# Memory keys and values of all four layers computed in the first front; y staged in the SwiGLU buffers, the next group's x loaded into its place

## The chip, the cores and the metric

The kernel runs on the 8 cores of one Trainium2 chip, each with its own part of the batch and the same program. Time is device microseconds (us) of the slowest core. A core has TensorE (PE, with its weight load PEld), VectorE (DVE), ScalarE (ACT), GpSimd (POOL, which here only issues the weight DMAs), SyncE (SP, which issues all other DMAs) and 16 DMA engines that serve all queues.

## The reference

Four layers of a streaming encoder. Each core has 2048 prompt columns and four sample streams of 64; memory tokens (256 per prompt stream) are the same input for every layer, so their keys and values depend on the layer's weights alone and not on x.

```python
for l in range(DEPTH):                       # DEPTH = 4, D_MODEL = 1024, D_FF = 2816
    mk, mv = split(rms_norm(mem_prompt, mem_norm_g[l]) @ w_mem_kv[l]); mk = rms_norm(mk, mk_norm_g)
    u = rms_norm(x, attn_norm_g) @ w_in      # q, k, v, conv inputs, mq
    mix = concat[rms_norm(window_attention), rms_norm(short_conv), rms_norm(memory_attention(mq, mk, mv))]
    h = x + mix @ w_out
    x = h + (silu(gate) * up) @ w_down       # gate, up = rms_norm(h) @ w_gate_up
```
Outputs are y (the last x) and the new caches, with mk and mv of every layer (`o_mk`, `o_mv`).

## The kernel before

A core's columns are cut in four groups g of T = 576 (512 prompt, 64 sample). 16 tasks t run the pairs (group, layer) in the order of `SEQ`: groups 0 and 1 alternate through layers 0 to 3 (t = 0 to 7), then groups 2 and 3 (t = 8 to 15). A task has a front (norm, input projection, attentions, convolution, output projection, second norm) and a dense part: 22 pairs `ug`/`uu` (gate and up, 16 matmuls each of 128x288) and 16 products `dn` of 22 matmuls, two of which make one chunk c of 128 rows of x. x is held as 4 tiles of 2 chunks for each of two groups at a time.

The order of every engine is written out by hand in four tables of stage names: `FIRST` (front of t = 0, with nothing beside it), `STEP` (dense part of s with the front of s + 1 mixed in), `STEP_LATE` (the same for s = 7 and 8, whose next front starts on a freshly loaded group) and `STEP_LAST` (dense part of t = 15). `ORDER` is the whole list; each engine walks it and does its part of every stage, strictly in that order, and waits on semaphores for the others.

Stages that the text names: `n1q`/`n1a` square x on ACT and add the squares on DVE (`sqt` has one buffer, so they alternate), `n1s` sums them on PE (`sqs`, L512), `n1r`, `n1x` scale x to `xa`. `n2q` to `n2x` do the same ahead of the dense part (`xf`). In the dense part `gc` (DVE) moves the gate out of PSUM to `gs0` or `gs1`, `se`, `sl`, `sr` (ACT) make its sigmoid in `sg0` or `sg1`, `mu` multiplies by up, `ac` (DVE) writes `act`. i mod 2 picks the buffer. `dd` (DVE) adds a `dn` product to x. PSUM has four tiles. `ou`/`oy` are the output projection and its addition to x.

Memory work of one layer: `mn` x8 (DVE, scaled memory `memn`, 128x256), `mk` x2 (PE 8 matmuls, ACT copy and square), `ml` x2 (PE 1 matmul, ACT Ln and Exp), `mx` x2 (DVE scale and cast, DMA of `o_mk`), `mv` (PE 16 matmuls, ACT two copies, DVE two casts, two DMAs of `o_mv`). Layer 0's stands in `FIRST`. Layers 1 to 3 come from the words in `STEP` where s is 1, 3 or 5. Their buffers are borrowed (`a_f`, `acc1`, `kf`, `yb`), so the raw memory is loaded again each time (`load_memory`, 4 DMAs of 256 KB).

Weights come through a ring of 8 buffers `w0` to `w7`: tile n is loaded when the last product of tile n - 8 has ended. Tiles 7 and 8 of a layer are those of `mk` and `mv`.

At the end of a group (dense parts of t = 6, 7, 14, 15), SP stores each tile of x to `yT` once its four `dd` are done. For t = 6 and 7 it then loads the next group's tile into the same buffer, when that tile's store has landed: p = 1 loads tile 0, p = 2 tile 1, p = 3 tiles 2 and 3. The first `n1q` of the next group waits for `ld_x`.

Of the kernel before, what the change touches and what calls it, by code (L numbers as in the profile page):

```python
# [44 lines left out]
n1q0 n1a0 n1q1 n1s0 n1a1 n1q2 n1a2 iu0 n1q3 n1a3 n1x0 n1r0 ie0 n1x1 n1x2 iu1 n1x3 hq0 ie1 hs0 hq1 n1x4 iu2 hs1 iu3 n1x5 hr0 ie2 hr1 n1x6 iu4  # L45
  n1x7 ie3 hx0 hq2 hs2 hq3 hr2 hx1 hs3 ie4 hx2 hq4 hr3 iu5 ie5 hs4 hr4 hx3 iu6 iu7 mq0 ie6 mq1 hx4 sc0 ie7 hq5 hq6 hs5 hr5 hs6 hx5 iu8 hr6
  mq2 mq3 ex0 hx6 ms0 pv0 iu9 da0 ie8 mn0 sc1 mn1 mn2 mn3 mr0 de0 mn4 mn5 mn6 ex1 mn7 ie9 mk0 mk1 nm0 ms1 pv1 da1 ml0 ml1 de1 iu10 mx0 ie10
  nm1 mv0 iu11 sc2 mx1 ie11 sc3 ex2 cv0 iu12 pv2 iu13 ex3 de2 pv3 de3 cv1 ie12 oq0 ie13 sc4 ex4 nm2 os0 oa0 sc5 nm3 ms4 pv4 or0 da4 ex5 ms5
  pv5 da5 de4 sc6 nm4 sc7 ox0 ex6 de5 nm5 de6 nm6 pv6 ex7 pv7 oq1 da7 os1 de7 os2 oq2 ou0 oa1 nm7 oa2 oq3 or1 ou1 oa3 ox1 or2 n2q0 ox2 oy0
  oy1 ou2 n2a0 oy2 ou3 n2q1 oy3 ou4 ou5 oy4 n2a1 oy5 ou6 oy6 n2q2 n2q3 ou7 n2a2 oy7 n2a3 n2x0 n2x1 n2s0 n2x2 n2x3 n2x4 n2r0 n2x5 n2x6 n2x7  # L50
# [135 lines left out]
def stage_order():  # L186
# [98 lines left out]
RS_AT, RS_OLD = ring(2, lambda st, t, i: int(st in ("hr", "or", "ml")))  # L285
# [69 lines left out]
def build_program():  # L355
# [30 lines left out]
    with ExitStack() as es:  # L386
# [99 lines left out]
        def tensor_program(e):  # L486
# [29 lines left out]
            for st, t, i in ORDER:  # L516
# [26 lines left out]
                elif st == "sc":  # L543
# [801 lines left out]
```

## Time and profile before

| | |
|---|---|
| time, median of 3 runs | 3178.81 us (3141.43 to 3266.07) |
| the profiled execution | 3141.58 us, its slowest core's span 3139.7 us |
| spans of the 8 cores | 3130.2 to 3139.7 us |
| PE | busy 3020.3 us, 96% |
| PEld | busy 2319.0 us, 74% |
| DVE | busy 2029.3 us, 65% |
| ACT | busy 1683.4 us, 54% |
| DMA queues, share of 16 engines | q0 (weights, from POOL) 76.8%, q1 (all of SP's) 3.1% |
| chain that ended last | PE 84%, DVE 8%, issue 4%, ACT 2%, DMA 2% |

The shares are means. The first 151 us, where nothing stands beside the front of t = 0, and the changes of group near 1499 and 1704 us are other stages than the dense rest.

### The profile page before, as it was taken

The page shows a single profiled execution, that of the slowest core. Times are in us where ns is not written, and L with a number is a line of the kernel's source. Part 1 is how long each engine was busy: PE and PEld are TensorE (multiplying, and loading weights), DVE is VectorE, ACT ScalarE, POOL GpSimd, SP SyncE. Part 2 cuts the span into 40 slices and gives each one's busy share as a digit, 9 for nine tenths or more (in the row PEclk, how much of TensorE's full clock was granted, in tenths as well). Part 3 has the DMA queues.
Part 4 walks back from the last instruction along what each step waited for, and adds up shares of the span by engine and source line. Part 5 has one row for each costly group of instructions (what it writes and reads, how often), then busy time and mean ns, then how long its engine had stood idle before and what let it go on. Part 6 is the DMA issues. An engine that isn't in the chain of part 4 may idle for free.

```text
span 3139.7 us, 69889 instructions; the slowest of 8 cores (3130.2 to 3139.7 us)
## 1 busy us (share of the span) xinstructions
PE 3020.3 (96%) x24501; PEld 2319.0 (74%) x24576; DVE 2029.3 (65%) x3386; ACT 1683.4 (54%) x2547; POOL 496.2 (16%) x908
## 2 busy tenths in 40 slices
PE   6599999999999999999898999999999999999999
PEld 3377877778777777877676777787777777777777
DVE  5666676666857667675565666667666685766653
ACT  5465563645646356472563735647364574635532
POOL 1011212112121111211111111121111212111111
PEclk9799999999999999999999999999999999999999
DMA  9486978869697796968869779696886968779696
GB/s 177 74 132 113 153 115 136 136 115 169 103 145 120 129 165 101 153 104 169 142 106 181 112 123 147 97 153 104 133 139 100 159 102 142 119 120 152 108 169 119
DMA packets 164784, 411.04 MB, mean 131 GB/s; under 512 B 48352, under 2 KB 56672, under 8 KB 164448
## 3 DMA queue, kind: packets, MB, share of 16 engines
q0 software_dynamic: 142464, 378.59, 76.8%
q1 hardware_dynamic: 21984, 27.97, 3.1%
q8 instruction: 211, 3.46, 0.4%
q14 instruction: 125, 1.02, 0.2%
HBM read 771.88 MB, written 14.20 MB: 250 GB/s over the span
## 4 chain that ended last, share of the span: by engine, by line
PE 84%; DVE 8%; issue 4%; ACT 2%; DMA 2%; DVEq 0%; ACTq 0%; SPq 0%
PE ps L506 56%; PE ps L657 22%; DVE yb L875 2%; PE ps L512 2%; DVE gs L1076 2%; PE ps L537 1%; DMA x<-xT 1%; PE ps L595 1%; DMA yT<-x 1%; PE ps L610 1%; DVE act L872 1%; ACT pT L796 1%; PE ps L558 1%; DVE a_f L872 1%; DVE gs L872 0%
## 5 line engine op out<-in xcount | busy, mean ns | idle before, releaser
L506 PE MATMUL ps<-xf,w 128*128 128x288 bf16 x11264 | 1449.1, 287 | 20.5 <-DVE gs L1076 8.2
L506 PEld LDWEIGHTS ps<-xf,w 128*128 128x128 bf16 x11264 | 1092.6, 98 | 360.7 <-issue 82.2
L506 PE MATMUL ps<-xa,w 128*128 128x288 bf16 x5376 | 699.0, 288 | 12.7 <-DVE xa L875 9.7
L657 PE MATMUL ps<-act,w 128*128 128x288 bf16 x5632 | 709.6, 286 | 1.2 <-DVE act L872 1.1
L657 PEld LDWEIGHTS ps<-act,w 128*128 128x128 bf16 x5632 | 549.7, 98 | 142.7 <-issue 4.6
L506 PEld LDWEIGHTS ps<-xa,w 128*128 128x128 bf16 x5376 | 528.3, 98 | 153.6 <-issue 17.5
L1120 POOL DMA_DIRECT2D w<-WA x536 | 285.7, 535 | 1620.9 <-PE ps L506 1228.9
L1076 DVE TENSOR_SCALAR gs<-ps 128x576 f32<-128x576 f32 x352 | 266.1, 756 | 210.8 <-PE ps L506 196.1
L826 ACT ACTIVATE sg<-gs 128x576 f32<-128x576 f32 x352 | 238.7, 678 | 289.9 <-DVE gs L1076 287.4
L869 DVE TENSOR_TENSOR x<-ps,x 128x288 f32<-128x288 f32 (+1 forms) x384 | 205.1, 553 | 269.8 <-PE ps L506 144.2
L872 DVE TENSOR_TENSOR gs<-ps,gs 128x576 f32<-128x576 f32 x352 | 265.9, 755 | 140.5 <-ACT sg L826 95.8
L734 ACT ACTIVATE sqt<-x 128x1152 f32<-128x1152 f32 x64 | 74.5, 1163 | 427.0 <-DVE x L869 363.2
L872 DVE TENSOR_TENSOR act<-gs,sg 128x576 bf16<-128x576 f32 x352 | 264.7, 753 | 53.3 <-ACT sg L832 50.3
L1122 POOL DMA_DIRECT2D w<-WD x256 | 135.5, 531 | 998.2 <-PE ps L506 703.3
L829 ACT ACTIVATE sg<-sg 128x576 f32<-128x576 f32 x352 | 238.0, 680 | 22.1 <-ACT sg L826 1.1
L832 ACT ACTIVATE sg<-sg 128x576 f32<-128x576 f32 x352 | 237.5, 678 | 16.9
L796 ACT ACTIVATE pT<-ps 128x1024 bf16<-128x1024 f32 (+1 forms) x192 | 181.6, 998 | 95.4 <-PE ps L558 93.4
L869 DVE TENSOR_TENSOR acc<-acc,sqt 128x576 f32<-128x576 f32 x176 | 133.0, 756 | 99.8 <-ACT sqt L734 42.3
L724 ACT ACTIVATE sqt<-x 128x1152 f32<-128x1152 f32 x64 | 74.3, 1162 | 181.6 <-DVE x L869 68.1
L709 ACT ACTIVATE rs<-ps 128x576 f32<-128x576 f32 x160 | 103.4, 646 | 122.7 <-PE ps L512 122.6
L875 DVE SCALAR_TENSOR_TENSOR xf<-x,gtab_sb,rsn 128x576 bf16<-128x576 f32 x128 | 99.6, 811 | 46.9 <-ACT rsn L711 46.9
L875 DVE SCALAR_TENSOR_TENSOR uq<-uq,gtab_sb,rs 128x576 bf16<-128x576 bf16 x96 | 78.2, 814 | 73.9 <-ACT rs L711 73.6
(117 smaller groups left out, 1961.8 us busy)
## 6 DMA issues: line engine op xcount, KB each, us to landing
w<-WA POOLq DMA_DIRECT2D x536, 512.0 KB, 9.7
w<-WD POOLq DMA_DIRECT2D x256, 352.0 KB, 5.6
x<-xT SPq DMA_DIRECT2D x16, 576.0 KB, 12.5
yT<-x SPq DMA_DIRECT2D x16, 576.0 KB, 9.7
a_f<-memT SPq DMA_DIRECT2D x16, 256.0 KB, 9.8
mkcTs<-mkcT POOLq DMA_DIRECT2D x16, 128.0 KB, 10.4
vall<-mvc POOLq DMA_DIRECT2D x64, 32.0 KB, 8.6
o_mv<-kf SPq DMA_DIRECT2D x8, 128.0 KB, 14.5
```

Source lines behind the costliest of these rows:

```text
L506: ins = e.matmul(u[:, 512 * si:512 * si + H], w[:, k, co:co + 128], src[:, k, H * si:H * si + H], start=n == 0, stop=n == len(ks) - 1)
L657: ins = e.matmul(u_dn[:, 512 * si:512 * si + H], w[:, k, :], act[:, 11 * hf + k, H * si:H * si + H], start=hf == 0 and k == 0, stop=hf == ...
L796: e.activation(out=out[:, k0:2, :], in_=halves(us[h][:], 512)[:, k0:2, :], func=AF.Exp, scale=0.125).then_inc(sems["act_ex"], 1)
L826: e.activation(out=sg[i % 2][:], in_=gs[i % 2][:], func=AF.Exp, scale=-1.0).then_inc(sems["act_se"], 1)
L829: e.activation(out=sg[i % 2][:], in_=sg[i % 2][:], func=AF.Ln, bias=1.0).then_inc(sems["act_sl"], 1)
L832: e.activation(out=sg[i % 2][:], in_=sg[i % 2][:], func=AF.Exp, scale=-1.0).then_inc(sems["act_sr"], 1)
L869: e.tensor_tensor(out=out, in0=a, in1=b, op=ALU.add).then_inc(sems[name], 1)
L872: e.tensor_tensor(out=out, in0=a, in1=b, op=ALU.mult).then_inc(sems[name], 1)
L875: e.scalar_tensor_tensor(out=out, in0=a, scalar=s, in1=b, op0=ALU.mult, op1=op1).then_inc(sems[name], 1)
L1076: e.tensor_scalar(out=halves(gs[i % 2][:]), in0=halves(U[U_AT["ug", t, i][0]][:]), scalar1=-40.0, scalar2=None, op0=ALU.max).then_inc(sems ...
L1120: e.dma_start(out=wb[n % NW][:], in_=WA[l, i]).then_inc(ld_w[n % NW], 16)
L1122: e.dma_start(out=wb[n % NW][:, 0:1408], in_=WD[l, i % 2, i // 2]).then_inc(ld_w[n % NW], 16)
```

## The change

1. The words `mn`, `mk`, `ml`, `mx`, `mv` leave `STEP`; `FIRST` is a new order of the same front that has the memory stages of all four layers in it (i runs over layers: `mn` 0 to 31, `mk`, `ml`, `mx` 0 to 7, `mv` 0 to 3). Raw memory and the scaled memory of each layer lie in `act`, mk and its output in `gs`, mv in `sg`, the scale in `xf`. The memory is loaded once.
2. In the last layer `dd` adds out of place into `gs0`, `gs1`, `sg0`, `sg1` (chunk c in buffer c mod 4). SP handles single chunks: after chunk c's second `dd` it issues the load of the next group's chunk c into x, then the store of chunk c from the stage buffer. All transfers of x and y are of 128x576 instead of 128x1152. The first two `gc` and `se` of the next dense part (t = 7, 8, 15) wait for the stores of chunks 4, 5, 6 and 7.

```diff
-MEMORY = ("mn", "mk", "ml", "mx", "mv")
-            elif st in MEMORY:
-                if s in (1, 3, 5):
-                    yield st, s + 1, i
...
+        mraw = act[:].rearrange("p j t -> p (j t)").bitcast(F32)[:, 0:2048]
+        memn = [act[:].rearrange("p j t -> p (j t)")[:, 4096 + 2048 * l:6144 + 2048 * l] for l in range(L)]
+        mkf = [[gs[l % 2][:, 256 * i:256 * i + 256] for i in range(2)] for l in range(L)]
+        ystage = [gs[0], gs[1], sg[0], sg[1]]
...
                 elif st == "se":
+                    if i < 2 and t and SEQ[t - 1][1] == L - 1:
+                        e.wait_ge(st_y[2 + i], 32 * (SEQ[t - 1][0] + 1))
...
                 elif st == "gc":
+                    if i < 2 and t and SEQ[t - 1][1] == L - 1:
+                        e.wait_ge(st_y[i], 32 * (SEQ[t - 1][0] + 1))
...
                 elif st == "dd":
+                    c = i // 2
+                    old = xc(t, c)[:, H * (i % 2):H * (i % 2) + H]
+                    if l < L - 1:
+                        new = old
+                    else:
+                        new = ystage[c % 4][:, H * (i % 2):H * (i % 2) + H]
...
+                        elif i % 2 == 0 and c > 3:
+                            e.wait_ge(st_y[c % 4], 16 * (2 * g + 1))
...
-                elif st == "ox" and i == 2 and t in (1, 3, 5):
-                    e.wait_ge(*done("dve_ox", t, i))
-                    load_memory()
...
-                elif st == "dd" and l == L - 1 and i % 4 == 3:
-                    p = i // 4
+                elif st == "dd" and l == L - 1 and i % 2 == 1:
+                    c = i // 2
                     e.wait_ge(*done("dve_dd", t, i))
-                    e.dma_start(out=yT[g, p], in_=x[g % 2][p][:].rearrange("p a t -> p (a t)")).then_inc(st_y[g % 2][p], 16)
                     if g < 2:
-                        for k in ((), (0,), (1,), (2, 3))[p]:
-                            e.wait_ge(st_y[g][k], 16)
-                            load_x(g + 2, k)
+                        load_x(g + 2, c)
+                    e.dma_start(out=yT[g, c // 2][:, T * (c % 2):T * (c % 2) + T], in_=ystage[c % 4][:]).then_inc(st_y[c % 4], 16)
```

PE at the end of the first front, before: L506 on `xa` is an `ou` product, L512 on `sqs` is `n2s`, L506 on `xf` the first gate and up products.

```order
L512 MATMUL ps1<-sqo,ones512 128x288 x2
L506 MATMUL ps2<-xa,w1 128x288 x16
L506 MATMUL ps0<-xa,w1 128x288 x16
L506 MATMUL ps3<-xa,w2 128x288 x16
L506 MATMUL ps1<-xa,w2 128x288 x16
L506 MATMUL ps2<-xa,w3 128x288 x16
L506 MATMUL ps0<-xa,w3 128x288 x16
L506 MATMUL ps3<-xa,w4 128x288 x16
L506 MATMUL ps1<-xa,w4 128x288 x16
L512 MATMUL ps2<-sqs,ones1024 128x288 x2
L506 MATMUL ps0<-xf,w5 128x288 x16
```

The same place now: L679 is `mk` (its source `act` is the scaled memory), L684 `ml`, L693 `mv`. The first rows here follow after `ou0`.

```order
L679 MATMUL ps1<-act,w4 128x256 x8
L509 MATMUL ps2<-xa,w3 128x288 x16
L684 MATMUL ps3<-sqh1,bd64 128x256
L693 MATMUL ps1<-w5,act 128x256 x16
L679 MATMUL ps3<-act,w4 128x256 x8
L509 MATMUL ps0<-xa,w6 128x288 x16
...
L679 MATMUL ps3<-act,w1 128x256 x8
L679 MATMUL ps0<-act,w1 128x256 x8
L684 MATMUL ps3<-sqh1,bd64 128x256
L693 MATMUL ps2<-w2,act 128x256 x16
L684 MATMUL ps1<-sqh0,bd64 128x256
L515 MATMUL ps0<-sqs,ones1024 128x288 x2
```

Between the first and the last `ou` product there are now 32 matmuls of `mk` and `mv`, and 34 more stand between the last `ou` and `n2s`; the rest of the moved work (layer 1) stands ahead of `ou0`.

SP at the end of group 1 (dense part of t = 7), before: `x10` to `x13` are the four tiles of the group.

```order
L1188 DMA yT<-x10 128x1152
L1188 DMA yT<-x11 128x1152
L1138 DMA x10<-xT 128x1152
L1188 DMA yT<-x12 128x1152
L1138 DMA x11<-xT 128x1152
L1188 DMA yT<-x13 128x1152
L1138 DMA x12<-xT 128x1152
L1138 DMA x13<-xT 128x1152
```

The same place now, its second half (chunks 4 to 7):

```order
L1156 DMA x12<-xT 128x576
L1205 DMA yT<-gs0 128x576
L1156 DMA x12<-xT 128x576
L1205 DMA yT<-gs1 128x576
L1156 DMA x13<-xT 128x576
L1205 DMA yT<-sg0 128x576
L1156 DMA x13<-xT 128x576
L1205 DMA yT<-sg1 128x576
```

Sixteen half-size transfers stand where eight whole ones stood, and each load stands ahead of the store of its chunk; no load waits for a store.

ACT at the start of the dense part of t = 7, which is the same in both kernels but for line numbers: L836, L839 and L842 are `se`, `sl` and `sr`, L729 is `n1q` of t = 8.

```order
L836 ACTIVATE sg0<-gs0 128x576
L839 ACTIVATE sg0<-sg0 128x576
L842 ACTIVATE sg0<-sg0 128x576
L729 ACTIVATE sqt<-x00 128x1152
L836 ACTIVATE sg1<-gs1 128x576
L839 ACTIVATE sg1<-sg1 128x576
L842 ACTIVATE sg1<-sg1 128x576
L836 ACTIVATE sg0<-gs0 128x576
L839 ACTIVATE sg0<-sg0 128x576
L729 ACTIVATE sqt<-x01 128x1152
L842 ACTIVATE sg0<-sg0 128x576
L729 ACTIVATE sqt<-x02 128x1152
```

Behind these rows comes the fourth `n1q`. What is new is not in the rows: the first L836 on `sg0` waits for the store of chunk 6, and the first on `sg1`, with three of the four `n1q` queued behind it, for the store of chunk 7.

## Rows read from the trace of the kernel before

**Rows 1.** Waits of PE, 200 to 3100 us: us in total, times, longest
```profile
PE ps L512 <- DVE sqs L869: 21.4, 2, 10.8
```
**Rows 2.** Timeline of PE, first gate product of a dense part: start, us, idle before
```profile
333.29 1.88 PE L506 MATMUL ps<-xf,w 128*128 128x288 bf16 x14
...
524.54 1.63 PE L506 MATMUL ps<-xf,w 128*128 128x288 bf16 x12
...
712.31 1.88 PE L506 MATMUL ps<-xf,w 128*128 128x288 bf16 x14
...
1470.47 1.76 PE L506 MATMUL ps<-xf,w 128*128 128x288 bf16 x13
...
1674.86 1.88 PE L506 MATMUL ps<-xf,w 128*128 128x288 bf16 x14
...
1879.36 1.88 PE L506 MATMUL ps<-xf,w 128*128 128x288 bf16 x14
```
**Rows 3.** Timeline of PE around the first stall at a change of group
```profile
1499.09 0.64 PE L512 MATMUL ps<-sqs,ones 128*128 128x288 bf16 x2 [10.82 <-DVE sqs L869]
1499.53 16.17 PE L506 MATMUL ps<-xf,w 128*128 128x288 bf16 x112
```
**Rows 4.** Windows: busy us (count) of PE, PEld, DVE, ACT, POOL; PEclk, DMA share, GB/s
```profile
1502.00:1504.00 2.00, 2.00 (x10) 1.29 (x9) 0.50 (x2) 1.29 (x2) 0.00 (x0) 0.50 1.11 182
1504.00:1506.00 2.00, 2.00 (x18) 1.54 (x16) 1.83 (x3) 0.00 (x0) 0.53 (x1) 0.95 1.01 156
```
**Rows 5.** The chain that ended last, 1440 to 1520 us: start, us, what
```profile
1471.27 12.38 DMA yT<-x
...
1483.71 12.14 DMA x<-xT
```
**Rows 6.** Timeline of ACT, the second `se` of the dense part of t = 7
```profile
1477.47 0.69 ACT L826 ACTIVATE sg<-gs 128x576 f32<-128x576 f32 x1 [0.63 <-DVE gs L1076]
```
**Rows 7.** Timeline of DVE: `dd8` and `dd9`, which end chunk 4
```profile
1454.32 1.12 DVE L869 TENSOR_TENSOR x<-ps,x 128x288 f32<-128x288 f32 x2 [2.01 <-PE ps L657]
```
**Rows 8.** The page, costliest groups: out<-in, count, busy us, mean ns, idle before
```profile
L869 DVE TENSOR_TENSOR acc<-acc,sqt 128x576 f32<-128x576 f32 x176 | 133.0, 756 | 99.8 <-ACT sqt L734 42.3
L724 ACT ACTIVATE sqt<-x 128x1152 f32<-128x1152 f32 x64 | 74.3, 1162 | 181.6 <-DVE x L869 68.1
```
**Rows 9.** One store to yT issued at 1463.1 us, issue to landing
```profile
DMA to landing us min/median/max: 11.0/11.0/11.0
```
**Rows 10.** DMA queues from 1468 to 1494 us: packets, MB, share of 16 engines
```profile
q0 software_dynamic: 734, 2.67, 64.5%
q1 hardware_dynamic: 706, 2.92, 36.5%
```
**Rows 11.** DMA queues from 298 to 304 us, q1 carrying the memory's loads
```profile
q0 software_dynamic: 218, 0.70, 74.6%
q1 hardware_dynamic: 231, 0.42, 27.2%
```
**Rows 12.** The last store to yT, issued at 3136.7 us, with q0 empty
```profile
DMA to landing us min/median/max: 2.8/2.8/2.8
```
**Rows 13.** DMA issues from 1440 to 1500 us: count, KB each, median us to landing
```profile
w<-WA POOLq DMA_DIRECT2D x12, 512.0 KB, 23.2
```
**Rows 14.** Windows of the end of the first front
```profile
82.00:110.00 28.00, 8.15 (x42) 2.31 (x42) 20.70 (x40) 17.49 (x29) 0.00 (x0) 0.60 0.43 85
110.00:133.00 23.00, 18.52 (x130) 13.58 (x130) 10.91 (x15) 4.65 (x4) 2.12 (x4) 0.87 0.50 85
```
**Rows 15.** Timeline of PE in the first front: last `ou`, `n2s`, first gate product
```profile
132.67 0.64 PE L512 MATMUL ps<-sqs,ones 128*128 128x288 bf16 x2 [4.35 <-DVE sqs L869]
...
141.00 7.46 PE L506 MATMUL ps<-xf,w 128*128 128x288 bf16 x41 [0.33 <-DVE xf L875]
```
**Rows 16.** Groups by shape, 340 to 460 us, with layer 1's memory work
```profile
L875 DVE SCALAR_TENSOR_TENSOR yb<-a_f,gtab_sb,mrstd 128x256 bf16<-128x256 f32 x8 | 3.6, 477 | 0.0
...
L1103 DVE CAST mkh<-a_f 128x256 bf16<-128x256 f32 x1 | 0.3, 296 | 0.1
```

More of the change, by code:

```diff
@@ L44 @@
 FIRST = """
[L45 to L50, printed above, removed]
+n1q0 n1q1 n1q2 n1a0 n1q3 n1s0 n1a1 iu0 n1a2 n1a3 iu1 n1r0 n1x0 n1x1 n1x2 ie0 hq0 ie1 hq1 hs0 iu2 n1x3 n1x4 hr0 hs1 ie2 iu3 hr1 n1x5 n1x6 hq2
+  ie3 iu4 hs2 n1x7 hq3 hx0 hs3 hr2 iu5 hq4 ie4 hr3 hs4 hr4 hx1 hx2 iu6 hx3 iu7 ie5 ie6 mq0 mq1 sc0 ie7 hx4 hq5 hq6 hs5 hr5 hs6 hr6 iu8 mq2
+  mq3 ex0 hx5 hx6 mr0 ie8 ms0 pv0 da0 mn0 mn1 mn2 de0 mn3 iu9 mn4 mn5 ie9 sc1 mn6 ex1 mn7 ms1 nm0 mk0 mk1 pv1 ml0 da1 de1 iu10 mx0 ml1 nm1
+  ie10 mv0 mx1 iu11 ie11 sc2 iu12 cv0 ex2 cv1 sc3 ex3 mn8 ie12 pv2 de2 de3 iu13 pv3 ie13 sc4 ex4 nm2 nm3 ms4 mn9 sc5 pv4 oq0 mn10 oa0 ex5
+  da4 ms5 mn11 mn12 mn13 os0 de4 mn14 pv5 or0 mn15 mk2 mk3 ml2 nm4 ml3 da5 sc6 mn16 mx2 ex6 sc7 ox0 de5 pv6 de6 nm5 ex7 nm6 pv7 da7 oq1 oa1
+  de7 nm7 mv1 os1 mn17 oq2 os2 oa2 ou0 oq3 mn18 oa3 or1 ox1 mn19 or2 ox2 mn20 mn21 mk4 mn22 mn23 mn24 ou1 ml4 oy0 mx3 oy1 mv2 mx4 mk5 ou2
+  oy2 n2q0 ml5 n2a0 ou3 mx5 n2q1 ou4 ou5 oy3 ou6 mn25 n2q2 ou7 mn26 mn27 oy4 n2a1 oy5 mn28 mn29 mn30 mn31 mk6 n2a2 oy6 oy7 n2q3 n2a3 mk7 mx6
+  mx7 ml6 mv3 ml7 n2x0 n2x1 n2s0 n2x2 n2x3 n2x4 n2r0 n2x5 n2x6 n2x7
 """
@@ L284 @@
 SQ_AT, SQ_OLD = ring(1, lambda st, t, i: int(st in ("n1q", "n2q", "oq")))
[L285 removed]
+RS_AT, RS_OLD = ring(2, lambda st, t, i: int(st in ("hr", "or")))
 RN_AT, RN_OLD = ring(1, lambda st, t, i: int(st in ("n1r", "n2r")))
@@ L916, in vector_program @@
                 elif st == "ie" and i == 4:
-                    if t in (1, 3, 5, 7):
-                        for kt in range(2):
-                            e.wait_ge(st_mv[kt], 16 * (l + 1))
                     e.wait_ge(*done("pe_iu", t, i))
@@ L1074, in vector_program @@
                         e.wait_ge(*done("dve_ac", t if i > 1 else t - 1, (i - 2) % NJ))
+                    else:
+                        for h in range(2):
+                            e.wait_ge(st_mk[i][h], 32)
+                    if i < 2 and t and SEQ[t - 1][1] == L - 1:
+                        e.wait_ge(st_y[i], 32 * (SEQ[t - 1][0] + 1))
                     e.wait_ge(*done("pe_ug", t, i))
@@ L1144, in sync_program @@
             e.dma_start(out=gtab[:], in_=gtab_in).then_inc(ld_gtab, 16)
-            for i in range(4):
-                load_x(0, i)
+            for c in range(8):
+                load_x(0, c)
             load_memory()
@@ L1152, in sync_program @@
                     e.wait_ge(*done("pe_iu", t, i))
-                    for k in range(4):
-                        load_x(1, k)
+                    for c in range(8):
+                        load_x(1, c)
                 elif st == "hx" and i == 4:
```

127 lines of the change are left out of this document (64 added, 63 removed).

## The prediction

> **What bounds the kernel now.** The page comes first: PE is busy for 96% of the span and makes 84% of the chain that ended last, so a gain must take matmuls or idle time from PE. The second view is the list of PE's waits: between 200 and 3100 us only one kind is large, `n1s` waiting for the squares of x, 21.4 us in two waits, the longer of 10.8 us [rows 1]. The third is PE's timeline, cut at the first gate product of each dense part [rows 2]. A step (dense part and the front beside it) takes 191.25 us with a layer's memory work in it (333.29 to 524.54) and 187.77 us without (524.54 to 712.31). The two steps that end and begin a group take more: 204.39 and 204.50 us. There PE stands still for 10.82 us ahead of `n1s` at 1499.09 us [rows 3] and then runs at half clock: granted 0.50 at 1502 to 1504 us and 0.95 right behind it [rows 4], which are the levels of 1.2 and 2.4 GHz, the lower one after the idle time. 144 matmuls ahead of the stall took 17.8 us (1470.47 to 1488.27), 0.124 each; the 112 behind it took 16.17 us instead of 13.9, so the clock adds 2.3 us. The chain through that stall is a store of y issued at 1471.27 us, which lands after 12.4 us, and the load of x that waited for it, 12.1 us [rows 5].
>
> **The dense parts lose matmuls.** Three layers of 34 matmuls (16 `mk`, 2 `ml`, 16 `mv`) leave the steps of s = 1, 3 and 5. Over the six steps from 333.29 to 1470.47 us, 1137.2 us passed; six of 187.77 make 1126.6. So -10.5 us. DVE, ACT and the 12 reloads of memory go too, but PE had no wait there, so they give nothing.
>
> **The first front grows.** The same 102 matmuls come in at 0.102 us each (3.48 us for 34), with DVE work of 24 `mn` at 0.48, 6 `mx` at about 0.48 + 0.30 and 6 casts at about 0.30 [rows 16], 18 us in all. The room is at the end of the front [rows 14]. From 82 to 110 us DVE is idle for 7.3 of 28 us and gets ten `mn`, one `mx` and two casts, 6.2 us. I went down the new order with these durations: the `mn` behind `oa` and between the two `ox` fall into its waits, but one stands in the convolution, five ahead of `nm4`, and one with `mx2` ahead of `ox0`, each before an operation that was ready. That is 4.1 us, of which I take 3.5. From the first `ou` on (110.1 us) it is PE's turn: 66 matmuls, 6.8 us, against the 4.35 us for which it waited ahead of `n2s` [rows 15]: +2.5. `n2r` now stands behind `ml7` on ACT: +0.8. PE stays busier before the dense part; at 141.00 us 41 matmuls took 7.46 us where 0.124 each makes 5.1 [rows 15], and I count a third of these 2.4 us back: -0.8. Sum +6.0. The bounds are 0 (each engine has room for what it gets) and +18 (all of DVE's work lengthens the chain). The two weight tiles of a layer pass through the same ring; in this stretch the DMA engines are busy for 0.43 and 0.50 of the time, so I cost them at nothing. If a tile were late there, PE would wait at `mk` or `mv` with the `ou` products queued behind; the upper bound of +18 has room for that.
>
> **At the change of group one wait replaces another.** x now comes early: no load waits for a store. But `se1` of the next dense part waits for the store of chunk 7, and ACT has `n1q1` to `n1q3` queued behind `se1`, and PE has `n1s` behind these. So the question is when that store lands (call it S). Before, `se1` ran at 1477.47 us [rows 6], 6.2 us after the last `dd`. From S on comes a chain that nothing shortens: `se1`, `sl1`, `sr1`, `se2`, `sl2` on ACT, 5 of 0.69 and their gaps, 3.7 us; then three times a square of 1.16 and two adds of 0.76 [rows 8], since `sqt` is one buffer: 3.5 + 4.8, and 0.6 for six hand-overs. `n1s` runs at S + 12.6.
>
> For S, the last four chunks count. Chunk 4 is ready at 1455.4 us [rows 7] and chunk 7 at 1471.2; each brings a load and a store, 8 transfers of 0.295 MB. Each is 128 row packets and 16 closing ones, 144, as many as a whole transfer had, but with 2304 bytes in a row instead of 4608. While both queues have work their packets go about one for one: 734 of q0 and 706 of q1 in 26 us [rows 10]. So a halved packet does not halve the time. A lone store landed after 11.0 us [rows 9]; 144 packets at 27.2 per us are 5.3 of it, 5.7 are latency. The price of 1152 packets is bounded by two rows: as bytes, 2.36 MB at the 112 GB/s of [rows 10], 21.0 us, S = 1455.4 + 5.7 + 21.0 = 1482.1; as packets, 1152 at 27.2 per us, 42.4 us, S = 1503.5. Nearest in size are the 2048-byte rows of the memory's loads, 231 packets in 6 us [rows 11], 38.5 per us: 29.9 us, S = 1491.0. I take this. `n1s` then runs at 1503.6 instead of 1499.1, +4.5 us (bounds -4.4 and +17.0). Twice: +9.0. PE is also held at `uu3` until `mu1` has run, but that lies inside the same wait. At t = 15 only stores are under way, and `se1` is late by a few us that PSUM's four tiles cover: 0.
>
> The Trainium skill (DMA: Bandwidth & Descriptors, Queues, rings and completion order) says that each DMA engine goes round robin between the queues that have work, by packets. The trace agrees, by the counts above.
>
> **The end.** The last store has half the bytes. The last whole one took 2.8 us [rows 12]; -0.6, between 0 and -1.4.
>
> **Sum.** -10.5 + 6.0 + 9.0 - 0.6 = +3.9 us, against the profiled execution's 3141.6 us (span 3139.7 and 1.9 around it): 3145.5 us. The median of the runs shown, 3178.8, lies 37 us above that execution; the forecast is for one like the profiled.
>
> **Rivals.** First, the store lands early and the stall goes. With q0 empty a whole store took 2.8 us [rows 12], and if the halved one keeps near that, `se1` is on time at 1477.5, `n1s` runs at 1490.1, and each change of group gains 9.0 us and the 2.3 of the clock: 3141.6 - 10.5 + 6.0 - 0.6 - 22.6 = 3113.9 us. For it speaks that loads no longer wait; against it that every store near 1471 us took 11 to 12 us. The skill's same page (Anatomy of one DMA) gives a transfer about 2.0 us and its bytes over 436 GB/s. By that, as an estimate, 0.295 MB land after 2.7 us, this rival's case; rows 5 contradict it where q0 is full.
>
> Second, the other side: the queue is priced by packets alone, S = 1503.5, 2 x 17.0 = +34.0, and the time is 3170.5 us. Its place is the stretch from chunk 4 to `se1`. It decides the sign of the whole from S = 1489 on (+2.5 each eats the other 5.1), and would pass 2%, 63 us, only from S near 1520. For it speaks the one-for-one sharing; against it that q1's packets of 2 KB ran at 38.5 per us.
>
> Third, the front gives less room than I read and takes all 18 us of DVE's work: 3157.5 us. Fourth, both low bounds hold (front 0, S = 1482.1): 3141.6 - 10.5 - 0.6 - 8.8 = 3121.7 us. Fifth, weights come late: a tile took 23.2 us to land at the change of group [rows 13], and is needed 7 tiles, at 32 matmuls of 0.124, so 27.8 us, after its issue. Only 4.6 us are spare; more small packets beside them could use these up and a like amount more at each change of group: 3145.5 + 9.2 = 3154.7 us.
>
> **Chances.** The forecast 0.42, stall gone 0.20, late store 0.16, dear front 0.10, both low 0.07, late weights 0.05. The range reaches from the first rival's 3114 to the second's 3170, and on to 3178 for the spread that the runs of before show: 3114 to 3178 us. The forecast's own range is 3135 to 3156. A change under 2%, 63 us, is about what a measurement of this kernel can't tell from none, and no case passes it: faster 0.03, same 0.92, slower 0.05.
>
> **What would show it.** Steps 1 to 6 all at 187.8 us in PE's timeline; the first gate product of t = 0 some 6 us later than before; no wait of `n1q` for x at the changes of group, but ACT's `se1` waiting for a store of y, and PE's wait ahead of `n1s` still there, of 10 to 20 us. Wrong it would be if `se1` runs at 1477 us on the old scale, if `n1s` does not wait, or if the front grows by over 12 us or not at all.

## The result, and the profile after

The changed kernel is slower by 0.63%: its time is 1.0063 times that of the kernel before, with an interval of [1.0048, 1.0077]. The forecast was +3.9 us, or 0.12%, on the profiled execution of before; that execution and the one after differ by 18.6 us.

| | before | after |
|---|---|---|
| time, median | 3160.12 us of 6 runs (3139.72 to 3654.83) | 3192.13 us of 6 runs (3157.28 to 3692.61) |
| profiled execution | 3141.58 us, span 3139.7 | 3160.13 us, span 3158.3 |
| spans of the 8 cores | 3130.2 to 3139.7 us | 3155.0 to 3158.3 us |

Of every kernel here some executions take longer, up to 3.7 ms, with some cores at a lower clock; the ratio and all readings that follow are of undisturbed executions or cores, in which the changed kernel takes 3157 to 3161 us and the one before 3140 to 3142 us.

The starts of the steps come first again, as in [rows 2]: the first gate product of a dense part in PE's timeline of the kernel after (start, us, operation).

```profile
344.22 2.00 PE L509 MATMUL ps<-xf,w 128*128 128x288 bf16 x15
...
1470.37 9.96 PE L509 MATMUL ps<-xf,w 128*128 128x288 bf16 x80
...
1683.51 2.74 PE L509 MATMUL ps<-xf,w 128*128 128x288 bf16 x21
...
1896.30 1.88 PE L509 MATMUL ps<-xf,w 128*128 128x288 bf16 x14
```

The first front and its dense part end at 344.22 us instead of 333.29: +10.9. The six steps up to the change of group take 1126.2 us instead of 1137.2: -11.0. The two that follow take 213.1 and 212.8 us instead of 204.4 and 204.5: +8.8 and +8.3. The last dense part takes 2.0 us more. Unrounded, these sum to +18.9; the stretch between 1896 us and the last dense part adds 0.3 and the end takes 0.6 away, which gives the 18.6 us between the spans.

The waits of PE between 200 and 3100 us, which answer to [rows 1] (engine, line, releaser: us in total, times, longest):

```profile
PE ps L509 <- DVE gs L882: 22.1, 17, 7.9
PE ps L515 <- DVE sqs L879: 17.6, 2, 8.8
```

`n1s` (L515) still waits twice, and a second large wait has come up, of gate and up products for `mu` (L882; the same kind of wait came to 5.9 us in 14 waits before). The timeline of PE at the first change of group (start, us, operation, idle before and its releaser) has both:

```profile
1470.37 9.96 PE L509 MATMUL ps<-xf,w 128*128 128x288 bf16 x80
1487.89 10.65 PE L509 MATMUL ps<-xf,w 128*128 128x288 bf16 x64 [7.56 <-DVE gs L882]
1507.33 0.64 PE L515 MATMUL ps<-sqs,ones 128*128 128x288 bf16 x2 [8.80 <-DVE sqs L879]
1507.77 16.56 PE L509 MATMUL ps<-xf,w 128*128 128x288 bf16 x112
```

PE stands still for 16.4 us there, where it stood for 10.8 [rows 3]. The same stretch in ACT's timeline says why. The two `se` (L836) wait for stores to `yT`, and the four squares `n1q` (L729) stand behind and between them:

```profile
1486.13 0.68 ACT L836 ACTIVATE sg<-gs 128x576 f32<-128x576 f32 x1 [24.85 <-DMA yT<-sg]
...
1488.27 1.15 ACT L729 ACTIVATE sqt<-x 128x1152 f32<-128x1152 f32 x1
1494.65 0.69 ACT L836 ACTIVATE sg<-gs 128x576 f32<-128x576 f32 x1 [5.23 <-DMA yT<-sg]
...
1498.14 1.15 ACT L729 ACTIVATE sqt<-x 128x1152 f32<-128x1152 f32 x1
...
1501.18 1.17 ACT L729 ACTIVATE sqt<-x 128x1152 f32<-128x1152 f32 x1 [1.31 <-DVE acc L879]
1504.23 1.16 ACT L729 ACTIVATE sqt<-x 128x1152 f32<-128x1152 f32 x1 [1.88 <-DVE acc L879]
```

The first row (`se0`) waits for the store of chunk 6, so `sg0` is late, `mu0` is late, and after 80 matmuls (five products) PE has no PSUM tile for `uu2`. The third (`se1`) waits for chunk 7's store, which the chain has as one row (start, us, what):

```profile
1471.56 22.95 DMA yT<-sg
```

So where [rows 5] had a store of 12.4 us and a load of 12.1 us one after the other, there is now one store of 23.0 us. The two DMA queues from 1468 to 1494 us, as in [rows 10] (packets, MB, share of 16 engines):

```profile
q0 software_dynamic: 922, 3.37, 78.6%
q1 hardware_dynamic: 862, 1.77, 24.5%
```

q1 moved six transfers, the loads and stores of chunks 5, 6 and 7, in these 26 us, almost to the last packet (864): 33.2 packets per us. Again it is about one of q1 for one of q0.

The first front in PE's timeline, from the first `ou` product to the first gate product:

```profile
114.71 4.00 PE L509 MATMUL ps<-xa,w 128*128 128x288 bf16 x16 [4.78 <-DVE xa L885]
...
136.96 1.91 PE L679 MATMUL ps<-act,w 128*128 128x256 bf16 x16
139.24 0.27 PE L684 MATMUL ps<-sqh,bd 128*128 128x256 bf16 x1 [0.37 <-ACT sqh L859]
139.57 1.91 PE L693 MATMUL ps<-w,act 128*128 128x256 bf16 x16
...
142.00 0.40 PE L515 MATMUL ps<-sqs,ones 128*128 128x288 bf16 x2 [0.41 <-DVE sqs L879]
145.68 0.40 PE L509 MATMUL ps<-xf,w 128*128 128x288 bf16 x1 [3.28 <-DVE xf L885]
```

`ou0` is 4.6 us later than before (110.13) and `n2s` 9.3 us later (132.67, [rows 15]).

### The profile page after: what moved, and what is told of

It reads as the page before. It is cut to its first block, busy times and chain, and to the rows that moved or that the text cites. A ratio compares the mean times of both kernels' runs of the same rounds, so it can differ in the third digit from the quotient of the medians.

```text
span 3158.3 us, 69993 instructions; the slowest of 8 cores (3155.0 to 3158.3 us)
## 1 busy us (share of the span) xinstructions
PE 3037.1 (96%) x24576; PEld 2322.3 (74%) x24576; DVE 2027.7 (64%) x3386; ACT 1686.7 (53%) x2547; POOL 496.3 (16%) x908
## 4 chain that ended last, share of the span: by engine, by line
PE 84%; DVE 7%; issue 3%; ACT 3%; DMA 2%; DVEq 0%; ACTq 0%; SPq 0%
PE ps L509 56%; PE ps L660 21%; DMA yT<-sg 2%; DVE yb L885 2%; PE ps L515 2%; PE ps L598 1%; DVE gs L1082 1%; PE ps L540 1%; PE ps L561 1%; PE ps L613 1%; ACT sg L842 1%; ACT sg L836 1%; DVE act L882 1%; ACT sg L839 1%; DVE acc L879 1%
## 5 line engine op out<-in xcount | busy, mean ns | idle before, releaser
L836 ACT ACTIVATE sg<-gs 128x576 f32<-128x576 f32 x352 | 239.1, 679 | 323.1 <-DVE gs L1082 243.8
L1082 DVE TENSOR_SCALAR gs<-ps 128x576 f32<-128x576 f32 x352 | 266.0, 756 | 213.1 <-PE ps L509 198.9
L882 DVE TENSOR_TENSOR gs<-ps,gs 128x576 f32<-128x576 f32 x352 | 266.1, 756 | 177.6 <-ACT sg L836 162.3
L879 DVE TENSOR_TENSOR x<-ps,x 128x288 f32<-128x288 f32 (+1 forms) x320 | 177.3, 573 | 204.1 <-PE ps L509 141.4
L882 DVE TENSOR_TENSOR act<-gs,sg 128x576 bf16<-128x576 f32 x352 | 264.9, 754 | 59.8 <-ACT sg L842 56.3
L839 ACT ACTIVATE sg<-sg 128x576 f32<-128x576 f32 x352 | 238.6, 681 | 21.5 <-ACT sg L836 0.4
L842 ACT ACTIVATE sg<-sg 128x576 f32<-128x576 f32 x352 | 238.1, 680 | 17.7 <-ACT sg L839 0.4
L879 DVE TENSOR_TENSOR acc<-acc,sqt 128x576 f32<-128x576 f32 x176 | 133.1, 756 | 86.1 <-ACT sqt L739 42.4
L729 ACT ACTIVATE sqt<-x 128x1152 f32<-128x1152 f32 x64 | 74.4, 1163 | 168.2 <-DVE acc L879 75.6
## 6 DMA issues: line engine op xcount, KB each, us to landing
yT<-sg SPq DMA_DIRECT2D x16, 288.0 KB, 10.8
```

The lines of the kernel that those rows point to most:

```text
L836: e.activation(out=sg[i % 2][:], in_=gs[i % 2][:], func=AF.Exp, scale=-1.0).then_inc(sems["act_se"], 1)
L839: e.activation(out=sg[i % 2][:], in_=sg[i % 2][:], func=AF.Ln, bias=1.0).then_inc(sems["act_sl"], 1)
L842: e.activation(out=sg[i % 2][:], in_=sg[i % 2][:], func=AF.Exp, scale=-1.0).then_inc(sems["act_sr"], 1)
L879: e.tensor_tensor(out=out, in0=a, in1=b, op=ALU.add).then_inc(sems[name], 1)
L882: e.tensor_tensor(out=out, in0=a, in1=b, op=ALU.mult).then_inc(sems[name], 1)
L1082: e.tensor_scalar(out=halves(gs[i % 2][:]), in0=halves(U[U_AT["ug", t, i][0]][:]), scalar1=-40.0, scalar2=None, op0=ALU.max).then_inc(sems ...
```

## The experiments

The theory after the result: the whole loss is in the x and y part, because y lies in buffers that the next dense part needs first; the memory part is an even exchange. The rival: the first front and the steps without memory work do not cancel, or the small transfers themselves cost, wherever y lies.

**One part alone.** The first kernel has the new `FIRST` and `STEP` and the old x and y; the second the other way round.

```diff
 # memory only: of the change, not taken
-                    if i < 2 and t and SEQ[t - 1][1] == L - 1:
-                        e.wait_ge(st_y[2 + i], 32 * (SEQ[t - 1][0] + 1))
-                    load_x(g + 2, c)          # whole tiles after their stores, dd in place, as before
 # x and y only: of the change, not taken
-FIRST with the memory stages of all layers; STEP keeps mn, mk, ml, mx, mv
```

> The memory part alone; x and y go as before the change (whole tiles, each load behind its tile's store, dd in place). Theory A (the two parts add up): the first front is 10.9 us longer, the dense steps 1 to 6 are 11.0 us shorter in sum, nothing else moves: 3141.5 us, ratio 1.000 within 0.002, and the steps at the change of group stay at 204.4 us. Theory B (part of the 17 us lost at the changes of group comes from the memory part, by its buffers or by other timing): those steps are longer than 206 us here and the time is over 3146 us.

> The x and y part alone; the memory work stays in the steps of s = 1, 3 and 5. Theory A: the whole loss is here. The steps at the change of group take 213 us instead of 204.4, the last step 2 us more, so 3141.6 + 17.2 + 2.0 - 0.6 = 3160 us, ratio 1.006. Theory B (the loss needs both parts): under 3150 us.

Memory alone: the fastest run took 3140.84 us beside 3137.81 of before in the same round; no ratio is on record. The trace is read on core 0, whose span is 3137.1 us (before: 3138.7). Its steps start at 344.64, 1471.02, 1673.93 and 1875.82 us: the front costs 11 us, the six steps give back 10.8, and the changes of group take 202.9 and 201.9 us, inside the 201.2 to 204.5 that the eight cores of the kernel before have for these two steps. Its first `n1s`:

```profile
1498.33 0.64 PE L514 MATMUL ps<-sqs,ones 128*128 128x288 bf16 x2 [9.51 <-DVE sqs L876]
```

x and y alone: 3158.24 us in the fastest run, spans of 3153.7 to 3156.4. The front is back at its old place, the six steps at 191.3 and 187.8 in turn, and the changes of group take 211.8 and 212.0 us:

```profile
1488.59 10.81 PE L507 MATMUL ps<-xf,w 128*128 128x288 bf16 x64 [7.69 <-DVE gs L875]
1507.45 0.64 PE L513 MATMUL ps<-sqs,ones 128*128 128x288 bf16 x2 [8.05 <-DVE sqs L872]
```

The last dense part, from its first gate product to the last matmul, has its extra 2.0 us here (131.36 us) and not with memory alone (129.36). So the loss belongs to the x and y part as a whole.

**y elsewhere.** The same transfers in the same order, but the sums go into `uq`, the buffer of the queries, which is free until the next front needs it. The waits of `gc` and `se` for stores go; `ie`, which writes `uq`, gets one that is long fulfilled.

```diff
-        ystage = [gs[0], gs[1], sg[0], sg[1]]
+        uqf = uq[:].rearrange("p c t -> p (c t)").bitcast(F32)
+        ystage = [uqf[:, T * i:T * i + T] for i in range(4)]
```

> The changed kernel with y staged in the memory of uq (8 x 1152 bytes of a partition, free from the last score of a front to the first projection of the next but one) instead of gs and sg; the DMAs and their order are the same, and gc and se wait for no store. Theory A (the wait of se for the store of chunk 7 is the cause): n1s is released by the load of chunk 7, which landed at 1490.8 us in the changed kernel, so n1s at 1494 instead of 1507.3, 13 us less at each change of group, and the 2 us of the last step come back: 3158 - 27 - 2 = 3129 us. Theory B (the DMA engines' load is the cause, whatever waits): n1s stays near 1507 and the time near 3158 us.

Measured: 3132.82 us in the median, ratio 0.9938 [0.9887, 0.9989]. That ratio makes the gain too large: beside the lowest times of before in the same round, 3138 to 3139 us, it is 0.2%. Still this kernel is faster than both, and 28 us faster than the change, with the same transfers in the same order; what differs is where y lies and who waits for it. The two steps take 199.7 and 198.2 us, the last dense part 129.4. `se1` is on time, and now the last `n1q` waits for x:

```profile
1478.89 0.69 ACT L837 ACTIVATE sg<-gs 128x576 f32<-128x576 f32 x1 [0.64 <-DVE gs L1081]
...
1492.76 1.16 ACT L730 ACTIVATE sqt<-x 128x1152 f32<-128x1152 f32 x1 [4.28 <-DMA x<-xT]
```

The transfers are as many and as small as in the change, so small transfers as such are not the cost; who waits for them is. On the eight cores the two steps take 197.3 to 199.7 us, and 210.8 to 213.9 in the change, so the difference is no matter of one core.

**Loads first.** As the last one, with the loads of chunks 4 to 7 all issued ahead of their stores, which nobody waits for now.

```diff
                     if g < 2:
                         load_x(g + 2, c)
-                    e.dma_start(out=yT[g, c // 2]..., in_=ystage[c % 4])
+                    for k in ((c,) if c < 4 or g > 1 else (4, 5, 6, 7) if c == 7 else ()):
+                        e.dma_start(out=yT[g, k // 2]..., in_=ystage[k % 4])
```

> As e3, and the stores of chunks 4 to 7 of groups 0 and 1 are issued behind the load of chunk 7. Only three loads are then under way between chunk 5 and chunk 7: 432 packets at the 33.5 per us that q1 moved in the changed kernel, from 1468 us: landed at 1481. Theory A: n1s has no wait for x, the stall and the slow clock behind it are gone, both steps at 193 us or less, 3158 - 41 - 2 = 3115 us. Theory B (the load of chunk 7 lands late whatever stands beside it): as e3, within 3 us.

Measured: 3128.61 us, ratio 0.9954 [0.9927, 0.9981]; the expected 3115 was missed by nearly 14 us. It is 4 us below y in `uq` alone, by the times of one round, though the two ratios stand the other way round. The wait for x is gone, and the steps take 196.7 and 197.2 us, because the stall only shrank:

```profile
1493.21 0.48 PE L516 MATMUL ps<-sqs,ones 128*128 128x288 bf16 x2 [3.78 <-DVE sqs L880]
1493.49 15.52 PE L510 MATMUL ps<-xf,w 128*128 128x288 bf16 x112
```

Now no transfer is late, but the order of the table: the last three squares stand behind `se2`, and with one buffer `sqt` they run 3.05 us apart (1487.06 and 1490.11 us on ACT, each released by DVE's addition). I had taken the stall for one of transfers alone.

**How late is the store, and what makes it late?** Three kernels keep y in `gs` and `sg`. The first issues each store ahead of its chunk's load. The second loads x in whole tiles, so that q1 has fewer packets but as many bytes. The third puts the four squares ahead of `se1` in ACT's order.

```diff
 # store first
-                    if g < 2:
-                        load_x(g + 2, c)
                     e.dma_start(out=yT[g, c // 2]..., in_=ystage[c % 4][:])
+                    if g < 2:
+                        load_x(g + 2, c)
 # whole tiles
-                        load_x(g + 2, c)
+                    if g < 2 and c % 2:
+                        load_x(g + 2, c // 2)
 # squares ahead of se1 (STEP_LATE)
-ug1 uu1 gc1 ac0 n1q0 n1a0 se1 sl1 sr1
-ug2 gc2 uu2 mu1 se2 mu2 sl2 n1q1 ac1 sr2 n1q2 n1a1 ac2 n1q3
-ug3 gc3 se3 uu3 sl3 n1a2 sr3 n1a3
+ug1 uu1 gc1 ac0 n1q0 n1a0 n1q1
+ug2 gc2 n1a1 n1q2 n1a2 n1q3 n1a3 se1 sl1 sr1 uu2 mu1 se2 mu2 sl2 ac1 sr2 ac2
+ug3 gc3 se3 uu3 sl3 sr3
```

> The changed kernel with each chunk's store issued ahead of the next group's load. Theory A (q1 works in order, se of the second buffer waits for chunk 7's store): that store is one transfer nearer, 144 packets at 33.5 per us, 4.3 us: it lands 18.7 us after chunk 7 is ready instead of 23.0, n1s runs 4.3 us earlier at both changes of group, 3158 - 9 = 3149 us. The load of chunk 7 then lands last, but only 3 us of work follow it ahead of n1s. Theory B (the landing is set by something else than the place in the queue): the store still lands after 23 us, 3158 us.

> The changed kernel with x loaded by whole tiles of 128x1152 once both chunks are done, ahead of the second chunk's store; stores stay by chunks. From chunk 5 to chunk 7's store q1 carries 5 transfers of 720 packets and 2.06 MB instead of 6 of 864 packets and 1.77 MB. Theory A (packets set the time): the store of chunk 7 lands 4.3 us earlier, 18.7 us after its issue, 3158 - 9 = 3149 us. Theory B (bytes set it): 25.8 us of work become 30.0, it lands 27 us after its issue, 3158 + 8 = 3166 us.

> The changed kernel with another order of STEP_LATE: n1q1, n1q2 and n1q3 stand ahead of se1 on ACT and their adds ahead of mu1 on DVE, nothing else. The store of chunk 7 lands as late as before (1494.6 us). Theory A (what costs is what is queued behind the wait): n1s needs only mu1 and the products behind it, 1494.6 + 1.7 + 3.9 = 1500.2 us instead of 1507.3, 7 us less twice: 3158 - 14 = 3144 us. Theory B (PE is held by uu3's PSUM tile alone and the squares are no part of it): n1s stays at 1507, 3158 us.

Store first: the profiled execution took 3151.84 us against 3160.13, with spans of 3144.3 to 3150.0. Its `se1`:

```profile
1492.72 0.68 ACT L836 ACTIVATE sg<-gs 128x576 f32<-128x576 f32 x1 [6.04 <-DMA yT<-sg]
```

That is 20.8 us after the step's start at 1471.90, where the change has 24.3 (1494.65 against 1470.37), and the steps take 209.7 and 206.8 us. In the mean over the eight cores and both changes of group it is 19.36 us against 23.84: 4.5 us earlier, where 4.3 were expected.

Whole tiles: 3155.67 us in the profiled execution. Its `se1`:

```profile
1490.77 0.68 ACT L836 ACTIVATE sg<-gs 128x576 f32<-128x576 f32 x1 [6.64 <-DMA yT<-sg]
```

The rates have to be compared where q1 has work throughout, since here its 720 packets are all but over at 1488 us. From 1472 to 1488 us q0 and q1 have, first in the change and then here:

```profile
q0 software_dynamic: 552, 2.01, 77.4%
q1 hardware_dynamic: 554, 1.13, 25.0%
```

```profile
q0 software_dynamic: 547, 1.99, 73.5%
q1 hardware_dynamic: 544, 1.42, 29.6%
```

With a quarter more bytes, q1 moved as many packets. The store of chunk 7 lands 20.4 us after its issue, against 23.0 in the change, and `se1` runs 21.8 us after the step's start at 1469.02: 2.5 us earlier than in the change (2.7 in the mean over the cores and both changes of group). One transfer fewer was under way, 144 packets: by packets it would be 4.3 us earlier, by bytes 4.0 later. So the price lies between the two and nearer to packets. The total must not be read alone: the steps at the changes gained 3.0 and 3.5 us, but this kernel's last dense part was 3.6 us longer (135.0 against 131.4). There `se1` ran 12.4 us after the first gate product, PE waited 3.1 us for the last `act` instead of 1.9, and the 331 matmuls behind that wait took 42.4 us instead of 40.7.

Squares first: 3152.33 and 3152.12 us in two runs, halfway between the two expectations. PE no longer waits for `n1s`, yet stands still:

```profile
1487.66 8.05 PE L509 MATMUL ps<-xf,w 128*128 128x288 bf16 x48 [7.88 <-DVE gs L882]
1500.37 4.00 PE L509 MATMUL ps<-xf,w 128*128 128x288 bf16 x16 [4.65 <-DVE gs L882]
1504.16 0.69 PE L515 MATMUL ps<-sqs,ones 128*128 128x288 bf16 x2
```

In ACT's order the squares are past `se1`, but `se0` waits for chunk 6's store until 1485.91 us, and the squares now hold up `se1` until 1497.67. The wait was moved, and only in part removed; the steps take 208.3 us each, 4.7 less than in the change.

**The front's size.** The memory-only kernel, with the `mn` of layers 1 to 3 writing 2 columns instead of 256. This leaves out the scaling of the memory of these layers; `mk` and `mv` read layer 0's, and every matmul and DMA stays.

```diff
-scaled(memn[lm][:, 256 * k:256 * k + 256], mraw[:, 256 * k:256 * k + 256], gcol(lm, 16 + k), mrstd[:], "dve_mn")
+n = 256 if lm == 0 else 2
+scaled(memn[lm][:, 256 * k:256 * k + n], mraw[:, 256 * k:256 * k + n], gcol(lm, 16 + k), mrstd[:, 0:n], "dve_mn")
```

> The memory part alone (as e1), but mn of layers 1 to 3 works on 2 columns instead of 256 and their mk and mv read layer 0's scaled memory, so the memory outputs of these layers are not the reference's. 24 DVE instructions fall from 0.48 to some 0.1 us, 9 us of DVE in the first front. Theory A (the front grew by DVE's chain ahead of the first ou product and by PE's matmuls behind it): the first ou product moves from 114.7 back to 111 us and the first gate product from 145.7 to 142 us. Theory B (DVE's work fell into its waits and latencies did it): both stay within 1 us. Theory C (DVE bounds the whole front's end): the first gate product is back at 137.

```profile
112.64 4.00 PE L508 MATMUL ps<-xa,w 128*128 128x288 bf16 x16 [4.77 <-DVE xa L882]
...
139.47 0.40 PE L514 MATMUL ps<-sqs,ones 128*128 128x288 bf16 x2 [0.37 <-DVE sqs L876]
143.19 0.40 PE L508 MATMUL ps<-xf,w 128*128 128x288 bf16 x1 [3.31 <-DVE xf L882]
```

`ou0` comes 2.1 us earlier than in the change, the first gate product 2.5, the first down product (282.00 against 284.50) 2.5. The cores of one run differ by some 3 us at these places, so the mean over all eight was read too: `ou0` 2.3 us earlier, the next step's start 2.6. So 24 `mn` make 2.5 of the front's 10.9 us; I had expected 3.7 at both places. The rest, which no run takes apart, lies in the other DVE and ACT work ahead of `ou0` and in PE's matmuls behind it.

**Cured.** The last two have y in `uq`, the loads first, and the squares spread in `STEP_LATE`. They differ in the memory part: the first has it where it was before the change, the second where the change has it.

```diff
-ug1 uu1 gc1 ac0 n1q0 n1a0 se1 sl1 sr1
-ug2 gc2 uu2 mu1 se2 mu2 sl2 n1q1 ac1 sr2 n1q2 n1a1 ac2 n1q3
-ug3 gc3 se3 uu3 sl3 n1a2 sr3 n1a3
+ug1 uu1 gc1 ac0 n1q0 n1a0 se1 sl1 n1q1 sr1
+ug2 gc2 n1a1 uu2 mu1 se2 n1q2 mu2 sl2 n1a2 ac1 sr2 n1q3 ac2
+ug3 gc3 n1a3 se3 uu3 sl3 sr3
```

> The memory work stands where it stood before the change. x and y go as in the change, but y is staged in uq, the x loads of chunks 4 to 7 go ahead of their stores, and in the list that orders the last dense part the four squares n1q follow sl1, se2, sl2 and sr2 with their adds, so that they no longer stand behind one another at its end. With y in uq and loads first, the first pair of sums n1s began late (3.78 us, released by the last add of squares) and the two steps behind a change of group took 196.7 and 197.2 us against 187.8 of any other. Theory A, these 3.8 us and the half clock behind them are the whole of the rest: each of the two steps takes 190 to 193 us, n1s has a wait under 1 us, and the median is some 10 us below that run's 3128.6: 3119 us (3114 to 3124). Theory B, the squares moved forward push back the gates that stand behind them by as much: the wait turns up ahead of a gate product, the steps stay at 196 or more, and the median is within 4 us of 3128.6.

> The same as the kernel beside it (y in uq, loads first, squares spread), with the change's memory part kept: memory of all layers in the first front. It tells whether that part is worth anything by itself once the changes of group are cured. Theory A, it is an even exchange: the first front ends 11 us later (first down product at 284.5 against 273.6 us in the profile of the change), and the three steps that no longer hold mn are 3.1 to 3.6 us shorter each, together 10 to 11: the median is within 3 us of the kernel beside it. Theory B, the later front also costs at the end (the last step was 2 us longer in the change): it is 2 us or more above the kernel beside it.

Memory as before: 3118.96 us (3118.26 to 3119.33), ratio 0.9928 [0.9914, 0.9943]. The steps take 192.5 us both, theory A's number:

```profile
1471.19 17.80 PE L508 MATMUL ps<-xf,w 128*128 128x288 bf16 x144
1490.28 0.41 PE L514 MATMUL ps<-sqs,ones 128*128 128x288 bf16 x2 [1.28 <-DVE sqs L873]
1490.52 13.88 PE L508 MATMUL ps<-xf,w 128*128 128x288 bf16 x112
```

Memory in the first front: 3120.66 us, ratio 0.9933 [0.9917, 0.9949], spans of 3114.2 to 3118.8 us beside 3113.3 to 3117.2. The medians differ by 1.7 us: theory A, an even exchange to within 2 us. Not wholly even, though: the runs of this kernel that can be compared (3119.4 to 3120.7 us) all lie above the six of the one beside it. The last dense part is 129.4 us in both, so what the change added there came from y's place. Both are faster than the kernel before by 0.7%, and 1.3% faster than the change.

## Why the prediction was wrong, by its own steps

| term | forecast | in the trace after |
|---|---|---|
| dense parts without memory work | -10.5 | -11.0 |
| first front | +6.0 | +10.9 |
| two changes of group | +9.0 | +17.0 |
| last dense part (t = 15) | 0 | +2.0 |
| end | -0.6 | -0.6 |
| sum | +3.9 | +18.6, with 0.3 elsewhere |

The forecast fell short by 14.7 us. Three terms were sized too low: the late store at the changes of group (8.0 us, nearly all by the rate of q1), the first front (4.9 us), and the last dense part, which was put at nothing because PSUM's four tiles would cover it (2.0 us). The sign came out as forecast, but that says little, since the forecast's own bounds reached to both sides of zero.

**Dense parts: right.** Steps 1 to 6 take 187.2 to 188.1 us each, and memory alone shows the same. (The difference of 1137.2 and 1126.6 is 10.6, not 10.5.)

**Change of group: the mechanism right, the rate of the queue mis-sized.** No `n1q` waits for x; `se1` waits for the store of chunk 7; `n1s` runs at S + 12.7 (1494.65 and 1507.33), forecast 12.6. S itself was forecast at 1491.0 us and is 1494.6. The step that failed is the 38.5 packets per us for q1, taken from the memory's loads [rows 11] because their rows were nearest in size. At this place q1 made 33.2. A likely reason, argued and not tested: from 298 to 304 us q0 loaded the narrower `WD` tiles, so that its packets were of 3.2 KB on average (0.70 MB in 218) and q1's of 1.8 (0.42 MB in 231), where at the change of group they are of 3.7 (3.37 MB in 922) and 2.1 (1.77 MB in 862). If the queues go on one for one and together move the 187 GB/s of [rows 11] (1.12 MB in 6 us), such a pair of packets would pass 33 times per us, as an estimate. At 33.2 the 864 packets of the last three chunks take 26.0 us instead of 22.4, and that is the 3.6 us. The other assumption, that q1 has work without a break from chunk 4 on, was wrong too, but cost nothing: chunk 4's two transfers were over early (3.5 and 6.8 us from issue to landing), SP had nothing to issue until 1463.0 us, and the last six began near 1468, where the forecast had them as well. Halving the rows raised q1's rate from 27.2 to 33.2 packets per us; equal bytes would have needed 54.

The Trainium skill (DMA: Bandwidth & Descriptors, Queues, rings and completion order) has each DMA engine go round robin by packets between queues with work. The trace agrees again: 922 to 862, and 552 to 554 where q1 is never out of work. The Trainium skill (DMA: Bandwidth & Descriptors, Anatomy of one DMA) fits a transfer issued from GpSimd with about 2.0 us and its bytes over 436 GB/s, by which 0.295 MB would take 2.7 us, as an estimate. The transfers of x and y are issued from SP: the last store, with q0 empty, took 2.1 us, and chunk 7's took 23.0 with q0 full and five transfers of its own queue ahead of it, so the measurement decides.

**What a late S costs: right, but a second store stands beside it.** The forecast named only chunk 7's store. Chunk 6's, which landed 19.7 us after its issue, holds `se0` and through `mu0` stops PE for 7.6 us at `uu2`. In the change as it is this lies inside the time up to `n1s`, as the forecast said of `uu3`, so it adds nothing to the sum. But it bars the cheap repair: with the squares ahead of `se1`, `n1s` ran without a wait and each step still took 208.3 us. What remains is 0.4 us of clock: the 112 matmuls behind the stall take 16.56 us, not 16.17.

**The front: the form right, the size too low.** `ou0` came 4.6 us late (forecast 3.5), of which `mn` is 2.1, as its removal showed. From `ou0` to `n2s` it is 27.3 us instead of 22.5, +4.8 where I had +2.5. Two things failed in that term: the 68 matmuls of `mk`, `ml` and `mv` (the forecast counted 66) cost 0.12 us each on average, not the 0.10 of the dense part's mean (eight of them ran from 118.50 us on at a granted clock of 0.50 and took 1.7 us), and 0.8 us of waits stayed (for `sqh` and `sqs`), where I let the matmuls fill the whole 4.35. From `n2s` to the first gate product it is +0.5 (forecast +0.8). The -0.8 for the clock did not come: the 112 matmuls behind the second stop of this stretch took 15.55 us, and 13.88 in the kernel before, so here the clock cost over a us. The kernel before has the last of these rows as the first here; the second is of the kernel after:

```profile
151.07 13.88 PE L506 MATMUL ps<-xf,w 128*128 128x288 bf16 x112
```

```profile
160.85 15.55 PE L509 MATMUL ps<-xf,w 128*128 128x288 bf16 x112
```

**t = 15: a cover that is none.** I let four PSUM tiles cover a late `se1`. `se1` ran at 3034.09 us. From there ACT and DVE run the chain `se`, `sl`, `sr`, `gc` in 3.86 us per pair, as the timeline of ACT shows, where PE needs 3.92 (before: 3033.10 and 3037.02 us, 3.92 apart):

```profile
3034.09 0.68 ACT L836 ACTIVATE sg<-gs 128x576 f32<-128x576 f32 x1 [2.08 <-DMA yT<-sg]
...
3037.95 0.68 ACT L836 ACTIVATE sg<-gs 128x576 f32<-128x576 f32 x1 [1.62 <-DVE gs L1082]
...
3041.81 0.69 ACT L836 ACTIVATE sg<-gs 128x576 f32<-128x576 f32 x1 [1.62 <-DVE gs L1082]
```

In the kernel before, `se1` ran 7.0 us behind the step's first gate product (3013.50 and 3006.49 us), and here 10.4 us (3034.09 and 3023.72): 3.4 us late. The chain catches up 0.06 us per pair, so 1.2 us over 20 pairs; 2.2 are still there when the down products want the last `act`, with nothing of a next front to put in between. PE's waits after 3000 us have it: 

```profile
PE ps L660 <- DVE act L882: 1.9, 1, 1.9
```

With y in `uq` the last dense part is back at 129.4 us.

**The rivals.** The stall did not go (first rival), the late store by packets came a third of the way (S = 1494.6 between 1491.0 and 1503.5), the dear front came 4.9 us of its further 12, and weights were not late: PE's list of waits has none for a DMA.

## What to carry to other kernels

Ask of a staging buffer who needs it next, not only whether it is free: in the two steps at the changes of group the same 16 transfers cost 17 us with y in the buffers that the next stage opens with, and gained 11 us with y in one that nobody wanted for a while. When several waits end close together, taking one away shows the next (store, load, order of the squares, 213 to 199 to 197 to 192.5 us per step), so before pricing a removed wait look at what the next three would be. Work that is moved from a full stage to one with idle time was here an even exchange to within 2 us, since PE has to run the same matmuls there: 11 us went and 11 came.

## What the runs showed of the hardware

The rate of a queue beside a full one went much more by packets than by bytes. From 1472 to 1488 us, where q1 has work throughout, it made 28.3 packets per us with whole rows of 4608 bytes (452 beside 458 of q0), 34.6 with rows of 2304 (554 beside 552) and 34.0 with a mixture of both (544 beside 547). So the packets of the two queues went one for one in all three, while q1's bytes per us were 0.114, 0.071 and 0.089 MB. The kernel before has there:

```profile
q0 software_dynamic: 458, 1.67, 64.6%
q1 hardware_dynamic: 452, 1.83, 37.5%
```

Halving the rows raised q1's rate by a factor of 1.2 and not of 2. What each could be from the rows at hand before the run differed by a factor of 1.4, and the sign of the forecast hung on less.

The 112 matmuls behind the stop ahead of `n1s` show what the clock takes for stops of different length, at the first change of group in five kernels: 13.88 us behind 1.28 us of waiting, 15.52 behind 3.78, 16.01 behind 6.18 (y in `uq`), 16.56 behind 8.80 and 16.17 behind 10.82. The windows of the kernel after have the granted clock (us, PE busy, PEclk, DMA share, GB/s):

```profile
1504.00:1507.00 3.00, 0.00 (x0) 0.50 0.13 26
1507.00:1512.00 5.00, 4.67 (x20) 0.50 0.01 3
1512.00:1520.00 8.00, 8.00 (x62) 0.92 0.48 72
```

The clock is at its lower level, 1.2 GHz, already while PE waits, and comes back behind 1512 us. A stop of 3.8 us cost 1.6 us in clock and one of 10.8 us 2.3, so most of it is paid by a short stop already; the 1.28 us one paid nothing. The length of the stop is not all: with x and y alone 8.05 us were followed by 15.62, and in the first front a stop of 2.36 us was followed by 13.88 before and one of 2.73 by 15.55 after. The last 331 matmuls of the program took 40.71 us behind a stop of 1.85 us (the change), and 42.38 and 42.44 behind 2.53 (squares first) and 3.14 (whole tiles).
